# Pooling map folded into the output projection, P's transposes inside the output rows, gate and up weights loaded in more and smaller turns

**Trace summary.** The page is one execution under the profiler, slowest core; times in us unless marked ns, Lnnn a source line. Parts: engine busy times, 40 slices in busy tenths (PEclk is TensorE's granted clock), DMA queues, the critical chain, the costliest instruction groups (busy, mean ns, idle before and its releaser), DMA issues.

```text
span 816.6 us, 12922 instructions; the slowest of 8 cores (807.3 to 816.6 us)
## 1 busy us (share of the span) xinstructions
PE 766.3 (94%) x4972; PEld 462.1 (57%) x5020; DVE 343.6 (42%) x750; ACT 288.2 (35%) x736; POOL 211.7 (26%) x278
## 2 busy tenths in 40 slices
PE   2789999899899999999999999999999999999997
PEld 1567777565555554555545555455554775466643
DVE  3383777776765431513224223322323333332125
ACT  1374778677552231223312222122311232222133
POOL 1274777556631122300320003200120003200010
PEclk9787999999999999999999999999999999999999
DMA  8999699944259798922440223202340035222001
GB/s 158 179 211 200 126 215 234 199 136 146 100 125 192 170 163 199 172 49 81 126 108 16 71 71 105 68 17 71 80 124 0 18 97 127 46 64 56 1 2 64
DMA packets 71182, 89.54 MB, mean 110 GB/s; under 512 B 36488, under 2 KB 52746, under 8 KB 71121
## 3 DMA queue, kind: packets, MB, share of 16 engines
q0 software_dynamic: 22800, 32.02, 24.9%
q1 hardware_dynamic: 47313, 56.04, 23.4%
q10 hardware_dynamic: 1008, 0.65, 0.4%
HBM read 89.01 MB, written 17.66 MB: 131 GB/s over the span
## 4 chain that ended last, share of the span: by engine, by line
PE 67%; DMA 2%; DVE 2%; issue 1%; POOL 1%; ACT 1%; SPq 0%; ACTq 0%; DVEq 0%; POOLq 0%
PE PS L612 19%; PE PS L589 17%; PE PS L596 17%; PE PS L687 6%; PE PS L571 2%; PE PS L677 1%; DMA pT<-pbf 1%; DMA y_p<-xn 1%; DMA xn<-sc_x 1%; POOL hb L1476 0%; DVE PS L1293 0%; ACT sig_x L980 0%; PE PS L661 0%; DVE xn L1297 0%; PE PS L532 0%
## 5 line engine op out<-in xcount | busy, mean ns | idle before, releaser
L589 PE MATMUL PS<-hT,wg 128*128 128x384 bf16 (+2 forms) x1056 | 179.2, 313 | 3.0 <-ACT sg L914 2.4
L596 PE MATMUL PS<-hT,wu 128*128 128x384 bf16 (+2 forms) x1056 | 179.1, 313 | 0.8 <-DVE actT L1247 0.8
L589 PEld LDWEIGHTS PS<-hT,wg 128*128 128x128 bf16 x1056 | 102.2, 98 | 60.5 <-ACT sg L914 3.2
L596 PEld LDWEIGHTS PS<-hT,wu 128*128 128x128 bf16 x1056 | 103.2, 98 | 55.2 <-DVE actT L1247 1.0
L1247 DVE TENSOR_TENSOR actT<-PS,sg 128x384 bf16<-128x384 f32 (+2 forms) x116 | 60.2, 519 | 153.8 <-PE PS L596 142.6
L914 ACT ACTIVATE sg<-PS 128x384 f32<-128x384 f32 (+2 forms) x116 | 53.1, 458 | 147.4 <-PE PS L589 116.6
L438 PE MATMUL PS<-hT,wA 128*128 128x256 bf16 (+1 forms) x576 | 77.7, 293 | 3.8 <-DMA wA<-w_in 3.8
L1420 POOL TENSOR_SCALAR stats<-stats 128x1 f32<-128x1 f32 (+1 forms) x50 | 12.5, 251 | 241.8 <-ACT hb L820 104.6
L1464 POOL TENSOR_TENSOR Pn<-Sb,stats 128x768 bf16<-128x768 f32 (+3 forms) x36 | 47.3, 1315 | 83.6 <-DVE stats L1206 77.9
L438 PEld LDWEIGHTS PS<-hT,wA 128*128 128x128 bf16 x576 | 59.1, 104 | 15.7 <-issue 4.2
L892 ACT ACTIVATE Sb<-Sb,stats 128x193 f32<-128x193 f32 (+3 forms) x132 | 57.6, 444 | 21.6 <-DVE stats L1192 20.6
(11 more groups left out here) (170 smaller groups left out, 944.7 us busy)
## 6 DMA issues: line engine op xcount, KB each, us to landing
xn<-x_p SPq DMA_DIRECT2D x16, 512.0 KB, 7.0
xr<-x_p SPq DMA_DIRECT2D x16, 512.0 KB, 6.0
sc_x<-xr SPq DMA_DIRECT2D x16, 512.0 KB, 7.4
xn<-sc_x SPq DMA_DIRECT2D x16, 512.0 KB, 4.0
xn<-sc_x POOLq DMA_DIRECT2D x11, 512.0 KB, 4.6
y_p<-xn SPq DMA_DIRECT2D x11, 512.0 KB, 2.6
wg<-w_gate POOLq DMA_DIRECT2D x4, 1024.0 KB, 17.6
wu<-w_up POOLq DMA_DIRECT2D x4, 1024.0 KB, 23.8
```

Of the source, the lines that this page charges most:

```text
L589: m = pe.matmul(PF[gbank][:, 0:n], wg[blk][:, k, cc:cc + 128], hT2[:, k, 0:n], start=(k == 0), stop=(k == 7))
L596: m = pe.matmul(PF[ubank][:, 0:n], wu[blk][:, k, cc:cc + 128], hT2[:, k, 0:n], start=(k == 0), stop=(k == 7))
```

**Old kernel.**

| | before |
|---|---|
| time, median of 3 runs | 836.11 us (820.6 to 921.57) |
| the profiled execution, its own time | 818.43 us |
| its span, slowest core (core 4) | 816.6 us |
| spans of all cores | 807.3 to 816.6 us |
| TensorE matmul busy | 766.3 us, 94% |
| VectorE, ScalarE, GpSimd busy | 343.6, 288.2, 211.7 us |

**Computes.**

```python
h = rmsnorm(x); q, k, v, u = split(h @ w_in)          # 512, 128, 128, 512 columns
a = sliding_window_attention(q, k, v)                 # 512 wide
for g, w in enumerate((2, 4, 8, 16)):                 # four groups of 128 channels
    diff = trailing_mean(u[:, g], w) - u[:, g]
    pool[:, g] = (diff @ w_pool[g]) * pool_scale[g]   # w_pool[g] is 128 x 128
x += rmsnorm(concat(a, pool) @ w_out)                 # w_out is 1024 x 1024
x += rmsnorm((silu(h2 @ w_gate) * (h2 @ w_up)) @ w_down)     # h2 = rmsnorm(x), 2816 wide
x += sigmoid(x @ w_ple_gate) * (p @ w_ple)
```

**Change tried.** The product `(diff @ w_pool * scale) @ w_out[pool rows]` is regrouped: in steps 4 to 6 TensorE transposes the scaled `w_pool` once (`wplT`), multiplies it by w_out's four pooling blocks (`fold`), and ScalarE writes the products over those blocks of `wo`. `w_out_rows` then takes `dT` directly, which gets two buffers, and `pool_map`, `pool_copy` and `plT` go. w_out is loaded in two parts, pooling rows first. In steps with `cc == 0` the transposes of P move from behind `w_out_rows` into its second half. The gate and up loads of blocks 0 to 3 were issued in pairs in steps 4, 8, 12 and 16; now each gate load is issued in steps 5, 11, 17 and 23, and each up load in steps 8, 14, 20 and 26.

```diff
     winA = sb("winA", [128, 4, 272], F32)
     winB = sb("winB", [128, 4, 272], F32)
     uTs = sb("uTs", [128, 16, 32], F32)
-    dT = sb("dT", [128, 4, 320], BF16)
+    wplT = sb("wplT", [128, 4, 128], BF16)
+    place["at"] += 1536
     kT_at = place["at"]
     kT = sb("kT", [128, 2048], BF16)
     qT = [sb("qT%d" % i, [128, 4, 4, 64], BF16) for i in range(2)]
...
     invc = sb("invc", [128, 64], F32)
     fixt = sb("fixt", [128, 4, 16], F32)
     stage = place["at"]
-    plT = [sb("plT0", [128, 4, 256], BF16), sb("plT1", [128, 4, 320], BF16)]
+    dT = [sb("dT0", [128, 4, 256], BF16), sb("dT1", [128, 4, 320], BF16)]
     aT = [sb("aT0", [128, 4, 256], BF16), sb("aT1", [128, 4, 320], BF16)]
     tmp_at = place["at"]
     place["at"] += 8192
...
                     m = pe.matmul(PF[bank][0:80, :], hT[1][:, k, 240:320], wA[:, k, 768:1280], start=(k == 0), stop=(k == 7))
                 m.then_inc(full[bank], 1)
 
-            def pool_map(s):
-                n = slot_len(s)
-                pe.wait_ge(d_dt, N_dt[WINDOWS[s][-1], 3])
-                if s == 0:
-                    pe.wait_ge(d_wpl, 1)
-                for gs in PL[s]:
-                    bank = next(ring)
-                    for sm, v in P.take(("pl", s, gs), bank, (a_pl, N_pl[s, gs])):
+            def wpl_transposes():
+
+                bank = next(ring)
+                for sm, v in P.take(("wplT",), bank, (a_wplT, 1)):
+                    pe.wait_ge(sm, v)
+                pe.wait_ge(d_wpl, 1)
+                for gi in range(4):
+                    m = pe.transpose(PSB[bank][:, gi * 128:(gi + 1) * 128], wpl[:, gi, :], ident[:])
+                m.then_inc(full[bank], 1)
+
+            def fold(gi):
+
+                if gi == 0:
+                    pe.wait_ge(a_wplT, 1)
+                    pe.wait_ge(ld_wop, 16)
+                for hf in range(2):
+                    bank = next(rows_ring)
+                    for sm, v in P.take(("fold", gi, hf), bank, (a_fold, gi + 1)):
                         pe.wait_ge(sm, v)
-                    for j, gi in enumerate(gs):
-                        m = pe.matmul(PF[bank][:, j * n:(j + 1) * n], wpl[:, gi, :], dT[:, gi, 0:n], start=True, stop=True)
-                    m.then_inc(full[bank], 1)
+                    pe.matmul(PF[bank], wplT[:, gi, :], wo[:, 4 + gi, hf * 512:(hf + 1) * 512], start=True, stop=True).then_inc(full[bank], 1)
 
             def scores(a):
                 kc0, nk, _ = keys_of(a)
...
                     m = pe.transpose(PSB[bank][:, b * 128:(b + 1) * 128], ckb[:, b, :], ident[:])
                 m.then_inc(full[bank], 1)
 
-            def w_out_rows(t):
+            def w_out_rows(t, item=None):
                 s = slot_of(t)
                 a, b_ = slot_cols(t)
                 if t == 0:
                     pe.wait_ge(ld_wo, 16)
-                pe.wait_ge(a_pl, N_pl[s, PL[s][-1]])
+                    pe.wait_ge(a_fold, 4)
+                pe.wait_ge(d_dt, N_dt[WINDOWS[s][-1], 3])
                 pe.wait_ge(a_o, 2 * t + 2 if t < 16 else NITEM)
                 for hf in range(2):
                     bank = next(rows_ring)
                     for sm, v in P.take(("mp", t, hf), bank, (d_x1, 2 * t + hf + 1)):
                         pe.wait_ge(sm, v)
                     for j in range(8):
-                        src = aT[s % 2] if j < 4 else plT[s % 2]
+                        if item is not None and (hf, j) == (1, 4):
+                            p_transposes(item)
+                        src = aT[s % 2] if j < 4 else dT[s % 2]
                         m = pe.matmul(PF[bank][0:b_ - a, :], src[:, j % 4, a:b_], wo[:, j, hf * 512:(hf + 1) * 512], start=(j == 0), stop=(j == 7))
                     m.then_inc(full[bank], 1)
 
...
                     scores(n)
                 if 0 <= n - LAG - 1 < NITEM:
                     p_times_v(n - LAG - 1)
+                if n == 6:
+                    fold(3)
                 if n == 0:
                     norm_transposes("n1", 2, next(ring))
                     norm_transposes("n1", 3, next(ring))
...
                 if cc == 0 and n in TR1_AT:
                     norm_transposes("n1", TR1_AT[n], next(ring))
                 if rows_first:
-                    w_out_rows(WO_AT[n])
-                if 0 <= n - LAG < NITEM:
+                    w_out_rows(WO_AT[n], n - LAG)
+                elif 0 <= n - LAG < NITEM:
                     p_transposes(n - LAG)
-                if 1 <= i < 9 and cc == 0:
-                    pool_map(i - 1)
+                if n == 4:
+                    wpl_transposes()
+                if n == 5:
+                    fold(1)
                 if cc != 0 and n in TR1_AT:
                     norm_transposes("n1", TR1_AT[n], next(ring))
                 if n in TR2_AT:
...
                         proj(i + 1, z)
                     if cc in (1, 3):
                         v_rows(2 * i + 2 + cc // 2)
+                if n in (4, 5):
+                    fold(2 * n - 8)
                 for c in GU_AT.get(n, ((), ()))[1]:
                     gate_up(0, c)
                 if n == 27:
...
                 else:
                     act.activation(out=vst[0:NS, :], in_=PF[b][0:NS, 0:128], func=AF.Copy).then_inc(a_v, 1)
 
-            def pool_copy(s):
-                n = slot_len(s)
-                for gs in PL[s]:
-                    key = ("pl", s, gs)
-                    full_of(key)
-                    act.activation(out=plT[s % 2][:, gs[0]:gs[-1] + 1, 0:n], in_=PF[P.bank(key)][:, 0:len(gs) * n].rearrange("p (g t) -> p g t", t=n),
-                                   func=AF.Copy).then_inc(a_pl, 1)
+            def wplT_copy():
+                full_of(("wplT",))
+                act.activation(out=wplT[:], in_=PSB[P.bank(("wplT",))][:, 0:512].rearrange("p (g t) -> p g t", g=4), func=AF.Copy).then_inc(a_wplT, 1)
+
+            def fold_copy(gi):
+                full_of(("fold", gi, 0)); full_of(("fold", gi, 1))
+                act.activation(out=wo[:, 4 + gi, :], in_=PQ[3], func=AF.Copy).then_inc(a_fold, 1)
 
             def exps(a):
                 nk = keys_of(a)[1]
...
                 i, cc = n // 4, n % 4
                 if 0 <= n - LAG - 1 < NITEM:
                     o_copy(n - LAG - 1)
+                if n == 6:
+                    fold_copy(3)
                 if i < 7:
                     for z in z_of(i + 1, *((), (4, 0), (3,), ())[cc]):
                         qk_copy(i + 1, z)
...
                     act.activation(out=ksT[:, :, 0:128], in_=PSB[P.bank(("ck",))][:, 0:512].rearrange("p (b t) -> p b t", b=4), func=AF.Copy).then_inc(a_ck, 1)
                 if n < NITEM:
                     exps(n)
-                if 1 <= i < 9 and cc == 0:
-                    pool_copy(i - 1)
+                if n == 4:
+                    wplT_copy()
+                if n == 5:
+                    fold_copy(1)
                 if n == 0:
                     v_copy(0)
                     v_copy(1)
...
                     mix_squares(WO_AT[n])
                 if i < 7 and cc in (1, 3):
                     v_copy(2 * i + 2 + cc // 2)
+                if n in (4, 5):
+                    fold_copy(2 * n - 8)
                 if n == 27:
                     v_copy(16)
                 if n in SQ1_AT:
...
                 s, p = w
                 win = ((winA, winB) if p == 0 else winS)[gi % 2]
                 dve.wait_ge(g_step, N_step[w, gi])
+                if s >= 2 and gi == 0:
+                    full_of(("mp", 2 * (s - 2) + 1, 1))
                 if p == 1:
-                    dve.scalar_tensor_tensor(out=dT[:, gi, 256:320].rearrange("p (b t) -> p b t", t=16), in0=win[:, 4 * gi:4 * gi + 4, 16:32],
+                    dve.scalar_tensor_tensor(out=dT[1][:, gi, 256:320].rearrange("p (b t) -> p b t", t=16), in0=win[:, 4 * gi:4 * gi + 4, 16:32],
                                              scalar=1.0 / POOL_W[gi], in1=uTs[:, 4 * gi:4 * gi + 4, 16:32],
                                              op0=ALU.mult, op1=ALU.subtract).then_inc(d_dt, 1)
                 elif s > 0:
-                    full_of(("pl", s - 1, PL[s - 1][-1]))
-                    dve.scalar_tensor_tensor(out=dT[:, gi, 0:256], in0=win[:, gi, 16:272], scalar=1.0 / POOL_W[gi], in1=uT[:, gi, 16:272],
+                    dve.scalar_tensor_tensor(out=dT[s % 2][:, gi, 0:256], in0=win[:, gi, 16:272], scalar=1.0 / POOL_W[gi], in1=uT[:, gi, 16:272],
                                              op0=ALU.mult, op1=ALU.subtract).then_inc(d_dt, 1)
                 else:
                     if gi == 0:
                         dve.wait_ge(ld_invc, 16)
                     dve.tensor_tensor(out=fixt[:, gi, :], in0=win[:, gi, 16:32], in1=invc[:, gi * 16:(gi + 1) * 16], op=ALU.mult).then_inc(d_fix, 1)
-                    dve.scalar_tensor_tensor(out=dT[:, gi, 0:256], in0=win[:, gi, 16:272], scalar=1.0 / POOL_W[gi], in1=uT[:, gi, 16:272],
```

(29 more changed lines are left out.)

**Estimate beforehand.** TensorE was taken to bound the kernel, so its work and waits in the attention stage count; the terms summed to 2 to 4 us gained on an undisturbed 820 us, giving 817 us, range 809 to 831.

**After the run.** New time over old: 1.012, so slower.

The changed kernel took 830.32 us (median of 5 runs, 826.44 to 846.24), the kernel before 820.7 us (median of 5, 820.0 to 921.57). Two of the five runs of each kernel were disturbed (in those of the changed kernel two cores each had a granted clock of 0.95, the others 0.97 or more); by the other three (826.44 to 830.32 us against 820.0 to 820.7 us) the change is slower, ratio 1.012 with a 95% interval of 1.0064 to 1.0175, that is 5 to 14 us. The profiled execution took 826.44 us, with spans of 815.1 to 824.6 us on the eight cores (before 807.3 to 816.6).

The account below looks back on a forecast made before the run.

Parts of the forecast that it names:

- bound by TensorE in the first stage: Attention stage: TensorE idles about 17 us in all between 40 and 240 us, so its removed work and few waits count.
- The load schedule: Gate and up loads spread out: at most some 2 us of the slowest core's time come back.
- the one wait that the old schedule made: TensorE 3.6 us behind the residual on core 4, which had waited for the x rows' transfer with DMA engines full.
- The prediction's counter case: w_out's half or fold copies awaited, norm chain slips, spread loads meet x rows in more steps: 826 us; no separate chance.
- The fold: TensorE: about 4.3 us of pooling map removed, eight matmuls and four small transposes added; net gain 0.5 to 2.3 us.
- new waits: Folds share one pair of banks and ScalarE copies each out: 1 to 2 us of new waiting expected there.
- the prediction's full-clock price: Four 512-column matmuls take 0.86 us; eight fold matmuls cost 1.7 us, up to 3.5 us if the clock is halved.
- the case that the prediction had named for the other side: The fold waits for w_out's half; with other slips in the norm chain and loads, 826 us; no separate chance.
- the sixteen of the prediction: ScalarE loses sixteen pooling copies.
- the waits for the attention copy: TensorE's waits for the attention output copy, 5.6 us in all, may shrink by 1 to 2 us.
- the place of P's transposes: Inside the output rows, they only make up for the distance that the removed pooling map gave.

**Why the prediction was right or wrong.**

**The main cause of the measured outcome is where the last two weight loads were put.** The change issues the gate and up loads of the fourth block in steps 23 and 26, from about 173 to 200 us, where the finished x rows are read back for the second norm. With the new load schedule alone, pooling map untouched, the kernel took 830.23 us against 820.77; with the old schedule put back into the changed kernel, 820.64 us; with the first three blocks on the old schedule and only these two loads late, 829.89 us against 819.47. The read-backs of 512 KB beside these two loads took 11.7 and 11.6 us to land on the slowest core (core 6), where the three of the same core took 5.0 to 5.7 us in the kernel before. ScalarE waits for the read-back with the attention copy still to do, and TensorE waits for that copy: 10.6 to 18.0 us a core instead of 5.6 to 6.6. Taking the two loads out of steps 23 and 26 while the others stay spread brought back only a part: 825.4 us with one load every two steps, 826.37 us with the last two issued in steps 17 and 20. In the first TensorE waited up to 6.7 us a core behind the residual instead, in the second the two loads of step 20 still met the read-back on most cores (up to 10.9 us of waiting). Whether the spreading costs something by itself stays open.

**The kernel is bound by TensorE in the first stage, so its few waits count: right.** On core 6, 11.7 us more of waiting for the attention copy (18.0 against 6.3) went with a span 8.7 us longer (824.6 against 815.9).

**The load schedule was predicted to give back at most 2 us: wrong, and this is the step that failed.** The prediction looked at the one wait that the old schedule made, 3.6 us behind the residual's x rows on the slowest core. That wait did go, on all eight cores, but it could give back less than 2 us: core 6 of the kernel before had no such wait, and its span was only 0.7 us shorter than the slowest (815.9 against 816.6). And the prediction did not ask what else is in transfer in the steps into which the loads move. In the kernel before, the last pair was issued at 137 to 138 us on the slowest core and its up load landed 26 us later, so the old schedule was finished before the read-back began at 175 to 183 us; the new one issues two loads into it. The term was a gain of up to 2 us and measured a loss of 9.5 us (820.77 to 830.23 with the new load schedule alone). The prediction's counter case, 826 us with the spread loads meeting x rows in more steps, had the right kind of mechanism, but got no weight in the sum and did not name the read-back. It was the read-back that waited: the wait for the residual's x rows went away, and ScalarE's waits for the first norm's x rows stayed near what they were (1.7 to 4.5 us a core before, 1.9 to 5.6 after).

**The fold was predicted to save 0.5 to 2.3 us of TensorE work and to cost 1 to 2 us of new waits: the parts were there, and no gain shows in the sum.** Fold and moved transposes alone measured a ratio of 1.0004 (0.9978 to 1.003). Timeline of TensorE on core 4, in the kernel before and then with the fold under the old schedule, from the norm transposes of step 4 to the first row of w_out:

```profile
56.25 0.61 PE L421 MATMUL PS<-ident,hb 128*128 128x128 bf16 x8 [2.26 <-ACT hb L829]
...
58.46 1.06 PE L473 MATMUL PS<-dT,wpl 128*128 128x256 bf16 x4
59.46 0.51 PE L489 MATMUL PS<-kT,qT 64*128 64x192 bf16 x4
...
76.63 0.81 PE L571 MATMUL PS<-wo,aT 128*128 128x512 bf16 x3
```

```profile
53.84 0.61 PE L420 MATMUL PS<-ident,hb 128*128 128x128 bf16 x8 [2.37 <-ACT hb L845]
...
57.46 1.03 PE L481 MATMUL PS<-wo,wplT 128*128 128x512 bf16 x2 [1.39 <-ACT wplT L897]
58.42 0.51 PE L496 MATMUL PS<-kT,qT 64*128 64x192 bf16 x4
...
75.65 0.61 PE L481 MATMUL PS<-wo,wplT 128*128 128x512 bf16 x2 [0.85 <-ACT wo L901]
...
77.86 1.03 PE L581 MATMUL PS<-wo,aT 128*128 128x512 bf16 x4
```

The stretch went from 20.38 to 24.02 us on this core, and from a mean of 18.6 to 23.1 us over the eight: 4.5 us. Part of it are the new waits, 1.39 us for the transposed `w_pool` and 0.85 us for a fold's copy; part is the clock, since the first pair of fold matmuls takes 0.96 us (57.46 to 58.42) at the 1.2 GHz level (granted clock 0.50), where the prediction's full-clock price was 0.43. On one core of the eight, core 5, TensorE also stood 4.0 us ahead of its first fold. That was the load of w_out's pooling rows, the case that the prediction had named for the other side: issued at 43.31 us, it took 20.4 us to land, until 63.7 us, and the fold started at 63.83. Given back later are the maps of the other slots: six of 0.53 us and the last, 320 columns wide, of about 0.66 by width, 3.8 us as an estimate. ScalarE lost eighteen pooling copies, not the sixteen of the prediction, and the waits for the attention copy shrank as predicted, from 5.6 to 6.6 us down to 3.8 to 6.1. What the place of P's transposes does by itself was not isolated.

**A lower clock adds to each wait.** On core 6 the granted clock is 0.86 from 160 to 215 us, 1.00 before the change. After TensorE had idled 6.75 us behind the first late load, 16 projection matmuls take 3.46 us instead of 2.34, which is 1.1 us on top of the wait. The Trainium skill's page "TensorE: Matmul & The Clock Gate", section "What's actually happening", says that the gate is set by how busy the array has recently been; this trace agrees, with the clock lower behind the two waits and at its full level ahead of them.

**Range and chances.** The median, 830.32 us, is inside the range of 809 to 831, at its edge; the forecast, a gain of 2 to 4 us, was on the wrong side. "Within 2%" was the right class. The prediction's own terms add up to anything from a loss of about 0.5 us to a gain of about 5, so "2 to 4" already took the load term near its upper bound.

**What to carry to other kernels.**

When loads are spread over time to relieve one transfer, list for each new place which other transfers run there and which engine waits for them: a short wait behind one engine was traded here for two longer ones in front of the busiest. A prefetch with slack, like a weight block issued in step 23 and read in step 38, should be finished before a stretch in which short transfers are on the path, rather than cut evenly; here the old schedule did that, and both spread schedules without loads in steps 23 and 26 still cost 0.5 to 0.8%. And work that is done once at the start is priced by its own place (lower clock, chained copies), not by the steady state whose work it saves.

**What the runs showed of the hardware.**

A 1 MB weight load (cast on the way, issued by GpSimd) slows a 512 KB store and a 512 KB read-back (both issued by SyncE), although different engines issue them. DMA issues of core 6 from 170 to 192 us, before and then after (KB each, median us to landing):

```profile
sc_x<-xr SPq DMA_DIRECT2D x2, 512.0 KB, 3.8
xn<-sc_x SPq DMA_DIRECT2D x1, 512.0 KB, 5.5
```

```profile
wg<-w_gate POOLq DMA_DIRECT2D x1, 1024.0 KB, 15.4
sc_x<-xr SPq DMA_DIRECT2D x1, 512.0 KB, 10.1
xn<-sc_x SPq DMA_DIRECT2D x1, 512.0 KB, 11.7
```

Store and read-back both take more than twice as long beside the load. The busier engines moved hardly more bytes: they were busy 0.70 of the time from 160 to 215 us for 148 GB/s, against 0.47 for 145 GB/s before. The Trainium skill's page "DMA: Bandwidth & Descriptors", section "Issuing engines are not separate DMA queues", says that transfers started by scalar, sync or gpsimd run on the same 16 engines and interleave; this trace agrees, 5.5 us becoming 11.7. Its section "Queues, rings and completion order" says that an engine takes turns between queues packet by packet; no run here shows the turns themselves.

Splitting the pairs did not shorten the time in which a weight load is under way. On the slowest core of each kernel the median time to landing of a single load was 15.8 us for gate and 14.2 us for up; in the pairs of the kernel before it was 17.6 us for the gate loads and 23.8 us for the up loads issued right behind them. So eight single loads are under way for longer in sum than four pairs, about 120 us (4 times 15.8 and 4 times 14.2) against about 99 (4 times 23.8 and the 1 us between the two issues), both estimates from these medians. Other transfers ran beside these loads in both kernels, so the medians are not the price of a load by itself.
